# Low parts of two operands moved from GpSimd to VectorE in a Strassen FFN, with the corner block in PSUM and the sums and copies in another order

**Profile.** The page is one execution under the profiler, slowest core; times in us unless marked ns, Lnnn a source line. Parts: engine busy times, 40 slices in busy tenths (PEclk is TensorE's granted clock), DMA queues, the critical chain, the costliest instruction groups (busy, mean ns, idle before and its releaser), DMA issues.

```text
span 3040.5 us, 47930 instructions
## 1 busy us (share of the span) xinstructions
PE 2857.5 (94%) x19208; PEld 2311.3 (76%) x19208; DVE 2049.2 (67%) x2752; ACT 1144.8 (38%) x2098; POOL 1684.9 (55%) x969
## 2 busy tenths in 40 slices
PE   7999999999999989999999999999998687999988
PEld 6989967678999979998676788998796675555443
DVE  8888785758888898997767588887546764112112
ACT  5333432545333443334235443334245841111111
POOL 6999844446988678785644488885443640000000
PEclk9999999999999999999999999999999788999999
DMA  4322312002222322322300032323230015999997
GB/s 154 112 97 91 132 71 96 2 5 108 106 103 94 115 84 84 113 95 116 114 35 2 29 125 84 115 94 136 83 125 1 22 42 211 412 424 423 423 423 326
DMA packets 51769, 412.44 MB, mean 136 GB/s; under 512 B 5728, under 2 KB 5984, under 8 KB 24416
## 3 DMA queue, kind: packets, MB, share of 16 engines
q1 hardware_dynamic: 51408, 408.03, 34.4%
q0 software_dynamic: 144, 1.38, 0.1%
HBM read 407.29 MB, written 2.10 MB: 135 GB/s over the span
## 4 chain that ended last, share of the span: by engine, by line
PE 69%; DVE 11%; DMA 7%; issue 5%; POOL 4%; ACT 4%; SPq 0%; DVEq 0%; ACTq 0%; POOLq 0%
PE banks L1924 7%; PE banks L1925 7%; PE banks L1926 7%; PE banks L1851 6%; PE banks L1720 5%; PE banks L2221 5%; DMA experts<-moe_w 5%; PE banks L1941 5%; PE banks L1942 4%; PE banks L1943 4%; PE banks L1799 3%; PE banks L2232 3%; PE banks L1991 2%; DMA ring<-ffn_w 2%; PE banks L2019 2%
## 5 line engine op out<-in xcount | busy, mean ns | idle before, releaser
L930 POOL TENSOR_TENSOR ring_lo<-ring,w_hi 128x1024 fp32r<-128x1024 f32 x252 | 697.3, 2780 | 157.8 <-ACT w_hi L1090 104.3
L1090 ACT ACTIVATE w_hi<-ring 128x1024 fp32r<-128x1024 f32 x256 | 270.8, 1058 | 459.8 <-PE banks L1926 446.4
L1941 PE MATMUL banks<-ffn_hidden,down_hi 128*128 128x512 f32 x704 | 277.3, 394 | 8.0 <-DVE x L2607 8.0
L1942 PE MATMUL banks<-ffn_hidden,down_hi 128*128 128x512 f32 x704 | 276.7, 393 | 0.0
L1943 PE MATMUL banks<-ffn_hidden,down_lo 128*128 128x512 f32 x704 | 276.1, 392 | 0.0
L2607 DVE SCALAR_TENSOR_TENSOR x<-banks,x 128x512 f32<-128x512 f32 x352 | 230.9, 684 | 62.5 <-PE banks L1943 61.0
L1924 PE MATMUL banks<-t_lo,w_hi 128*128 128x256 f32 x960 | 271.7, 283 | 0.0
L1925 PE MATMUL banks<-t_hi,w_hi 128*128 128x256 f32 x960 | 269.7, 281 | 0.0
L1926 PE MATMUL banks<-t_hi,ring_lo 128*128 128x256 f32 x800 | 225.4, 282 | 0.0
L2221 PE MATMUL banks<-experts,mix 128*64 128x256 f32 x1520 | 190.0, 391 | 16.2 <-DMA experts<-moe_w 16.2
L1924 PE MATMUL banks<-lower_lo,w_hi 128*128 128x256 f32 x640 | 185.2, 289 | 21.1 <-ACT ffn_more L1175 18.8
(11 more groups left out here) (448 smaller groups left out, 8239.3 us busy)
## 6 DMA issues: line engine op xcount, KB each, us to landing
experts<-moe_w SPq DMA_DIRECT2D x47, 2048.0 KB, 17.7
ring<-ffn_w SPq DMA_DIRECT2D x43, 2048.0 KB, 7.6
experts<-moe_w SPq DMA_DIRECT2D x48, 1024.0 KB, 18.1
ring<-mix_w SPq DMA_DIRECT2D x24, 1536.0 KB, 6.6
ring<-second_w SPq DMA_DIRECT2D x16, 1536.0 KB, 6.3
ffn_more<-ffn_w SPq DMA_DIRECT2D x44, 512.0 KB, 3.8
mix<-ffn_w SPq DMA_DIRECT2D x44, 512.0 KB, 7.8
expert_table<-moe_w SPq DMA_DIRECT2D x16, 1024.0 KB, 14.8
```

The lines of the kernel that those rows point to most:

```text
L930: pool.tensor_tensor(operand_lo(G, i), operand(G, i), operand_hi(G, i).bitcast(F32), ALU.subtract).then_inc(w_split, 1)
L1090: act.activation(operand_hi(G, i), operand(G, i), ACT.Copy).then_inc(w_high, 1)
L1941: mm(bank[4 + q % 4], w_hi, g[:, f, 1], start=f == 0, stop=False)
L1942: mm(bank[4 + q % 4], w_hi, g[:, f, 0], start=False, stop=False)
```

**Old kernel.**

| what | value |
|---|---|
| median of 3 runs | 3045.5 us (3037.74 to 3049.19) |
| the profiled execution | 3042.3 us, its span 3040.5 us |
| TensorE busy | 2857.5 us, 94% |
| VectorE busy | 2049.2 us, 67% |
| ScalarE busy | 1144.8 us, 38% |
| GpSimd busy | 1684.9 us, 55% |

**Computes.**

```
def swiglu(x, wg, wu, wd):
    return (jax.nn.silu(x @ wg) * (x @ wu)) @ wd
...
for l in range(DEPTH):
    x = x + 0.5 * swiglu(rmsnorm(x, ffn1_norm[l]), ffn1_wg[l], ffn1_wu[l], ffn1_wd[l])
    ...
    x = x + 0.5 * swiglu(rmsnorm(x, ffn2_norm[l]), ffn2_wg[l], ffn2_wu[l], ffn2_wd[l])
```

**Modification.**

- `low(G, 5)` and `low(G, 6)` go from GpSimd's queue to VectorE's, between the `add` of down columns 1 and 2. They raise `corner_added` instead of `w_split`, so its counts are renumbered (`added`, `split`), and P5 and P6 wait for `corner_added` alone.
- C22 is gone: the lower right block goes to the free half of bank 2 + a. The gate and up products of the second half are then scaled by one 512-wide instruction instead of two 256-wide ones.
- The sums are made in the order s1, s2, s4, w2. The low parts of operands 0, 1, 2 wait for sum 4, 2, 3 (before 3, 3, 4), that of 4 for sum 3.
- The first pair of each FFN: both corner copies of the second pair and its `high(3)` move into it on ScalarE. In FFNs 1 and 3 (F even) the copies of P0 stand before Silu; in 2 and 4 they stand behind it and behind `high_t4` and `high(3)`. On VectorE, for F even T4, its T2 low part and the last sum move before the first hidden part; for F odd w2 goes from early to the end.
- `low_t4` follows `low_t3` at once on GpSimd.

```
+    added = lambda G: 6 * (G - opened(G))
+    split = lambda G, i: 5 * G - opened(G) + i
...
-    V15, C22 = two_halves(ffn_more[:, 1024:1536]), two_halves(ffn_more[:, 1536:2048])
+    V15 = two_halves(ffn_more[:, 1024:1536])
```

GpSimd:

```
-                    pool.wait_ge(sum_ready, corners(G) + (4 if i == 2 else 3))
+                    pool.wait_ge(sum_ready, corners(G) + (4, 2, 3)[i])
                 if not opens(G) and i == 4:
-                    pool.wait_ge(sum_ready, corners(G) + 4)
+                    pool.wait_ge(sum_ready, corners(G) + 3)
...
                     low_t3(F)
-                low(G, 5)
-                if j == 1:
                     low_t4(F)
-                low(G, 6)
```

ScalarE:

```
-                    act.wait_ge(sum_ready, corners(G) + (None, 1, None, 4, 3, 2)[i])
+                    act.wait_ge(sum_ready, corners(G) + (None, 1, None, 3, 2, 4)[i])
...
                     high_t3(F)
-                    silu(G, 0)
+                    if F % 2:
+                        silu(G, 0)
                     high_t2(F)
                     down_high(G, 0)
+                    if F % 2:
+                        high_t4(F)
+                        high(G + 1, 3)
                     corner(G + 1, 0, 0)
                     corner(G + 1, 0, 1)
-                    high_t4(F)
+                    if F % 2 == 0:
+                        silu(G, 0)
+                        high(G + 1, 3)
+                    corner(G + 1, 1, 0)
+                    corner(G + 1, 1, 1)
+                    if F % 2 == 0:
+                        high_t4(F)
                     continue
-                high(G, 3)
                 if j > 1:
+                    high(G, 3)
                     corner(G, 0, 0)
                     corner(G, 0, 1)
...
-                corner(G, 1, 0)
-                corner(G, 1, 1)
+                if j > 1:
+                    corner(G, 1, 0)
+                    corner(G, 1, 1)
```

TensorE, product(i):

```
-                    pe.wait_ge(w_split, turn(G, i) + 1)
+                    if i < 5:
+                        pe.wait_ge(w_split, split(G, i) + 1)
...
                         if i in (5, 6):
-                            pe.wait_ge(corner_added, corners(G) + 2 * i - 9 + a)
+                            pe.wait_ge(corner_added, added(G) + 2 * i - 7 + a)
```

VectorE:

```
+        def low(G, i):
+            dve.wait_ge(w_high, turn(G, i) + 1)
+            V.tensor_tensor(operand_lo(G, i), operand(G, i), operand_hi(G, i).bitcast(F32), ALU.subtract).then_inc(corner_added, 1)
...
-            V.tensor_tensor(C22[:, a], bank[2 + a][:, 0:HALF], V15[:, a], ALU.add).then_inc(corner_added, 1)
+            V.tensor_tensor(bank[2 + a][:, HALF:T], bank[2 + a][:, 0:HALF], V15[:, a], ALU.add).then_inc(corner_added, 1)
...
-            V.tensor_tensor(GATES[1][:, HALF:T], C22[:, 0], rms[:, HALF:T], ALU.mult)
-            V.tensor_tensor(GATES[1][:, 0:HALF], bank[2][:, 0:HALF], rms[:, 0:HALF], ALU.mult).then_inc(gate_scaled, 1)
+            V.tensor_tensor(GATES[1], bank[2], rms, ALU.mult).then_inc(gate_scaled, 1)
...
-                V.tensor_tensor(bank[3][:, HALF:T], C22[:, 1], rms[:, HALF:T], ALU.mult)
-                step(V.tensor_tensor(bank[3][:, 0:HALF], bank[3][:, 0:HALF], rms[:, 0:HALF], ALU.mult))
+                step(V.tensor_tensor(up, up, rms, ALU.mult))
```

VectorE, ffn, j == 0:

```
                     make_t1(F)
-                    sums(G + 1, 0, 1)
-                    if F % 2 == 0:
-                        sums(G + 1, 2)
+                    sums(G + 1, 0)
                     dve.wait_ge(sums_ready, c.next(sums_ready))
                     V.tensor_scalar(rms, bank[7], 1.0 / D, EPS, ALU.mult, ALU.add).then_inc(mean_ready, 1)
                     low_t1(F)
+                    if F % 2 == 0:
+                        sums(G + 1, 1)
                     dve.wait_ge(root_ready, c.next(root_ready))
                     step(V.reciprocal(rms, rms))
                     if F % 2:
                         dve.wait_ge(t_pool, 4 * F + 2)
+                        sums(G + 1, 1)
+                    else:
                         sums(G + 1, 2)
                     first_gate(G)
                     first_scaled(G)
+                    if F % 2 == 0:
+                        make_t4(F)
+                        low_t2(F)
+                        sums(G + 1, 3)
                     first_hidden(G)
                     parts(G, 0, bank[3])
-                    make_t4(F)
                     if F % 2:
+                        make_t4(F)
                         dve.wait_ge(t14_ready, 2 * F + 2)
-                    sums(G + 1, 3)
-                    low_t2(F)
+                        sums(G + 1, 2)
+                        low_t2(F)
+                        sums(G + 1, 3)
```

VectorE, j > 0:

```
-                add(G - 1, 0, 1, 2, 3)
+                add(G - 1, 0, 1)
+                low(G, 5)
+                low(G, 6)
+                add(G - 1, 2, 3)
```

More of the change, by code:

```diff
@@ L2499, in sums @@
                 elif n == 1:
+                    dve.wait_ge(sum_ready, first + 1)
+                    V.tensor_tensor(s2, s1, w[0], ALU.subtract).then_inc(sum_ready, 1)
+                elif n == 2:
+                    raw_landed(dve, G)
+                    dve.wait_ge(sum_ready, first + 2)
+                    V.tensor_tensor(s4, w[1], s2, ALU.subtract).then_inc(sum_ready, 1)
+                else:
                     raw_landed(dve, G)
                     V.tensor_tensor(w[2], w[0], w[2], ALU.subtract).then_inc(sum_ready, 1)
-                elif n == 2:
-                    dve.wait_ge(sum_ready, first + 1)
-                    V.tensor_tensor(s2, s1, w[0], ALU.subtract).then_inc(sum_ready, 1)
-                else:
-                    raw_landed(dve, G)
-                    dve.wait_ge(sum_ready, first + 3)
-                    V.tensor_tensor(s4, w[1], s2, ALU.subtract).then_inc(sum_ready, 1)
         def x_lows(F, *list_):
@@ L2547, in last_corner @@
             dve.wait_ge(strassen, 2 * turn(G, 5) + a + 1)
-            V.tensor_tensor(C22[:, a], bank[2 + a][:, 0:HALF], V15[:, a], ALU.add).then_inc(corner_added, 1)
+            V.tensor_tensor(bank[2 + a][:, HALF:T], bank[2 + a][:, 0:HALF], V15[:, a], ALU.add).then_inc(corner_added, 1)
         def upper_right(G, a):
-            dve.wait_ge(corner_added, corners(G) + 1 + a)
+            dve.wait_ge(corner_added, added(G) + 3 + a)
             step(V.tensor_tensor(bank[a][:, HALF:T], bank[a][:, HALF:T], V16[:, a], ALU.add))
@@ L2581, in second_gate @@
                 return
-            dve.wait_ge(corner_added, corners(G) + 3)
+            dve.wait_ge(corner_added, added(G) + 5)
             step(V.tensor_tensor(bank[2][:, 0:HALF], bank[2][:, 0:HALF], V1[G % 2][:, 0], ALU.add))
-            V.tensor_tensor(GATES[1][:, HALF:T], C22[:, 0], rms[:, HALF:T], ALU.mult)
-            V.tensor_tensor(GATES[1][:, 0:HALF], bank[2][:, 0:HALF], rms[:, 0:HALF], ALU.mult).then_inc(gate_scaled, 1)
+            V.tensor_tensor(GATES[1], bank[2], rms, ALU.mult).then_inc(gate_scaled, 1)
         def second_hidden(G):
@@ L2593, in second_hidden @@
             else:
-                dve.wait_ge(corner_added, corners(G) + 4)
+                dve.wait_ge(corner_added, added(G) + 6)
                 step(V.tensor_tensor(bank[3][:, 0:HALF], bank[3][:, 0:HALF], V1[G % 2][:, 1], ALU.add))
-                V.tensor_tensor(bank[3][:, HALF:T], C22[:, 1], rms[:, HALF:T], ALU.mult)
-                step(V.tensor_tensor(bank[3][:, 0:HALF], bank[3][:, 0:HALF], rms[:, 0:HALF], ALU.mult))
+                step(V.tensor_tensor(up, up, rms, ALU.mult))
             dve.wait_ge(silu_ready, 2 * G + 2)
```

**Estimate beforehand.** TensorE, busy 94%, was taken as the bound, with stops for corner copies and `add`. 6.0 + 6.0 + 8.2 + 9.9 + 15.4 + 2 - 9.0 - 4 = +34.5 on 3042.3 gave 3077; range 3012 to 3105.

**After the run.** Run time went up by 1.2%.

The changed kernel takes 3078.28 us (median of 4 runs, 3076.93 to 3081.26); the kernel before, on the same chip, 3044.86 (4 runs, 3037.74 to 3049.19). The ratio is 1.0122, 95% interval [1.0107, 1.0138]: slower by 1.2%. The forecast was 3077, with a range of 3012 to 3105. The profiled execution took 3078.85, its span is 3077.0, which is 36.5 more than before's 3040.5.

A forecast was written before the change was run, and what follows sets the result against it.

The forecast's parts named there:

- Turns: VectorE and GpSimd operations on two SBUF operands alternate, one whole instruction each, counted 1.15 us on VectorE, 2.4 on GpSimd.
- the P5 terms: Second pair of each FFN: P5 starts later, by 4.2 us in FFN 4, 8.1 in FFN 3, 6.4 in FFN 1.
- the dips: TensorE's granted clock falls behind a stop of over 2 us; each such dip was charged 1.8 us.
- The four second pairs: Second pair (j = 1) of each FFN: P5's delay plus a clock dip, +6.0, +6.0, +8.2 and +9.9 us.
- The waits by place: Signs in second pairs: P5 waits about 5 us for VectorE; P1 stops under 1 in FFNs 2 and 4.
- Rotary pairs: FFN 1, pairs 2 to 10: GpSimd's sine work delays P5 by 4.2 us three times, 2.2 twice; net +15.4.
- The new wait: Ordinary pair: P5 waits for low 5, low 6 and first corner, done at 20.8 against 22.5: cost 0.
- The +2 for late weights: One ordinary pair starts its sums at 10.0 because its weights land late: +2 us in all.
- rival 3: Much slower: weights usually land after 9.65 and each of 21 ordinary pairs loses 1.8 us: 3115; chance 0.08.
- What is won: FFNs 2 to 4, around the second pairs: waits for `add` and their dips go, -9.0 us.
- the operation of 9.7 us: A 256-wide VectorE operation, unexplained by turns, cost 7.6 us before; half the runs may lack it: -4.
- Rival 1: Faster: VectorE rarely waits for a turn, first corner within 15 us of the second hidden part: -36.5, 3006; chance 0.2.

The follow-up runs named there:

- the version with the least time: Changed kernel with FFNs 1 and 3's hidden parts first, low 6 behind the first corner except in last pairs, TensorE's two waits back: 3032.43 us, ratio 0.9978.

**Why the prediction was right, point by point.**

The forecast of 3077 met 3078.3, and its mechanism in the FFNs is the one that the runs show. That it came so near is luck: two errors cancelled, the FFNs gave 20.9 of the 34.5 forecast, and 15.6 came from where nothing had been forecast.

- **Turns.** The rule that VectorE and GpSimd alternate in operations on two SBUF operands held in every second pair of the changed kernel, though not everywhere (9.94 and 8.88 us for one sum with the low parts back, 9.74 in the earlier trace rows). Its size was off: counted 1.15 + 2.4 = 3.55 for a pair of turns, measured 3.3 to 3.4. Over some six turns that is about 1.2 us, the error of the P5 terms: P5 came later by 3.0 in FFN 4 (forecast 4.2), 6.7 in FFN 3 (8.1) and 5.3 in FFN 1 (6.4), and the dips behind it cost 1.6 each (charged 1.8). The four second pairs cost 6.9, 4.3, 8.3 and 4.6 against 8.2, 6.0, 9.9 and 6.0 forecast: 6.0 of the missing 13.6. The rule of the Trainium skill that was cited for these turns (SBUF — State Buffer, "SBUF: two separate sides") agrees with the 3.3 to 3.4 here.
- **The waits by place.** P1 in FFNs 2 and 4: forecast 0.7, measured 0.62 and 0.65. D01 in FFN 1: forecast to start at 60.45, measured 59.18. The second hidden part in FFN 3: forecast 18.9 after the pair's start (1101.6 less 1082.7), measured 18.4. P5 in the second pairs: "about 5", measured 4.06 to 4.56.
- **Rotary pairs.** Forecast 4.2 three times and 2.2 twice; measured 3.41, 3.41, 3.40, 2.31 and 2.34. Net 13.3 against 15.4. The run without the sine work shows that it is the whole cause.
- **Ordinary pairs.** The new wait was costed at 0, with the first corner done at 20.8; it is done at 21.0 and costs 0. The +2 for late weights did not come, so rival 3 had nothing.
- **What is won.** -9.0 forecast for the pairs behind the second ones; measured -6.2, -1.5 and -1.1. One term was too small: the operation of 9.7 us is absent from the changed kernel's profile, and its 7.6 us with it, where 4 had been set. The reading of the earlier trace rows also left out P0's copy, 9.5 us before (line 1173); 6.7 of it stayed in FFN 1, as the working said, and the 2.5 in FFN 3 went.
- **The step that failed** is the one not taken: the change takes two waits a pair out of TensorE's queue, and this was costed at nothing and not even named. With the waits back 9.1 of the 12.3 us by which the mixers' stretches had grown were gone, but the changed kernel's median fell by no more than its intervals allow (3078.3 to 3071.0); in the version with the least time the 10 us are clear. It shows in no view of the FFNs, where the change is, but in the two mixers.
- **Rival 1** (VectorE rarely waits for a turn, 3006) fell: the sums of the second pairs took 2.1 to 3.4, most of them 3.3, and the first corner was done 19.6 to 20.6 us behind the second hidden part, not 15. The advice cited for it (the Trainium skill, GPSIMD Engine Reference, "Engine selection": elementwise work to VectorE) is right by the duration of a single operation, 1.2 against 2.4, and wrong by the result here: +23 us for that move alone, about half of it in the FFNs' pairs.
- **A bound.** 3060 is called the forecast with half the rotary term, but 3076.8 less 7.7 is 3069. The outer range does not hang on it.

What stays open: how the 23 and 30 us of the low parts divide between VectorE's queue and TensorE's two waits, other than by the stretches above, the 3 us that the first mixer's stretch still has with the waits back (two of its 20-us windows there show a clock of 0.91, in the attention that the change doesn't touch), and why VectorE sometimes loses several turns in a row.

**What to carry to other kernels.**

When an operation moves to an engine that shares a port, count it as a turn of both engines and ask which product's wait now stands behind it; then order that engine's queue by who is waited for first. Here the same two low parts cost some 26 us less when one of them stood behind the corner that TensorE needed sooner. And compare the stops of untouched stretches before and after: a change in the number of instructions on TensorE can move a stop there; here that was 10 us for two waits a pair, more than the best version gains over the kernel before (7).

**What the runs showed of the hardware.**

- A low part moved off GpSimd doesn't free GpSimd's turn: its next operation takes it (t_lo on VectorE 2.50, the low part behind it 3.36), so the mover pays a whole turn, unless GpSimd has nothing ready (FFN 3: idle 2.4, and a sum of 1.21 instead of 3.42).
- The two engines' alternation has exceptions: sums of 9.94 and 8.88 us on VectorE, and a 256-wide product of 9.74, while GpSimd went through its operations unslowed (4.75 for two).
- A stop of TensorE of 3.7 to 4.3 us in a run of small products, with a packet of the instruction queue arriving 2.3 to 2.4 us before it ends, grew from 0.5 to 1.1 us by the removal of two satisfied waits a pair from TensorE's queue, and shrank to 0.35 and 1.34 when these came back (0.35 to 1.34 in all five kernels with the waits, 2.66 to 4.28 in all nine without).
- Behind the stop of 3.69 the granted clock fell to 0.70 and 0.72 for 6 us. The 20 us behind the small products' start hold 16.3 us of busy TensorE, where before they held 18.9.
